# Moving the modulation dot products to the end of each feed-forward step on VectorE, in a two-layer hybrid transformer

**Profiler page.** How to read it: one execution, slowest core, us unless ns; L and a number is a source line. 1 busy time by engine, 2 the same in 40 slices (tenths; PEclk the granted TensorE clock), 3 DMA queues, 4 the chain that set the end, 5 groups by cost and what they waited for, 6 DMA issues and landing times.

```text
span 1617.5 us, 24053 instructions
## 1 busy us (share of the span) xinstructions
PE 1547.2 (96%) x10076; PEld 1271.0 (79%) x10076; DVE 878.4 (54%) x1385; ACT 639.8 (40%) x957; POOL 200.4 (12%) x172
## 2 busy tenths in 40 slices
PE   5999999998999999989999999999999899999998
PEld 3888777775557768778888888788988668989998
DVE  4387235644443225588745553687276474665553
ACT  5622243252533223443114322543345554554452
POOL 0000002223001110021002200000014301121130
PEclk9999999999999999999999999999999999999999
DMA  8231233131121143356555554131332323455552
GB/s 362 105 107 54 94 135 117 43 113 65 65 85 66 61 168 109 126 187 206 205 186 192 194 202 156 46 120 53 133 126 74 111 92 131 164 186 184 183 184 98
DMA packets 36588, 213.82 MB, mean 132 GB/s; under 512 B 3905, under 2 KB 7361, under 8 KB 12673
## 3 DMA queue, kind: packets, MB, share of 16 engines
q1 hardware_dynamic: 36480, 212.29, 37.2%
HBM read 210.18 MB, written 2.10 MB: 131 GB/s over the span
## 4 chain that ended last, share of the span: by engine, by line
PE 88%; DVE 5%; ACT 3%; issue 2%; DMA 1%; POOL 0%; SPq 0%; DVEq 0%; ACTq 0%; POOLq 0%
PE ps L544 10%; PE ps L1088 10%; PE ps L1089 10%; PE ps L1090 10%; PE ps L546 10%; PE ps L545 10%; PE ps L522 6%; PE ps L725 2%; PE ps L918 2%; PE ps L555 2%; PE ps L556 1%; PE ps L557 1%; PE ps L655 1%; PE ps L1033 1%; PE ps L656 1%
## 5 line engine op out<-in xcount | busy, mean ns | idle before, releaser
L546 PE MATMUL ps<-parts 128*128 128x512 f32 (+1 forms) x960 | 330.8, 345 | 0.0
L1090 PE MATMUL ps<-parts 128*128 128x512 f32 (+1 forms) x960 | 323.6, 337 | 0.0
L1088 PE MATMUL ps<-parts 128*128 128x512 f32 (+1 forms) x928 | 313.1, 337 | 4.0 <-DVE parts L1847 4.0
L1089 PE MATMUL ps<-parts 128*128 128x512 f32 (+1 forms) x928 | 313.0, 337 | 0.0
L1847 DVE TENSOR_TENSOR parts<-ring,parts 128x1024 fp32r<-128x1024 f32 x124 | 151.8, 1265 | 142.5 <-ACT parts L1400 142.5
L1400 ACT ACTIVATE parts<-ring 128x1024 fp32r<-128x1024 f32 x124 | 124.5, 1051 | 247.9 <-PE ps L1090 239.3
L546 PEld LDWEIGHTS ps<-parts 128*128 128x128 f32 x960 | 182.6, 190 | 22.9
L1090 PEld LDWEIGHTS ps<-parts 128*128 128x128 f32 x960 | 183.0, 191 | 19.2
L544 PE MATMUL ps<-parts 128*128 128x512 f32 (+1 forms) x544 | 193.7, 356 | 3.5 <-issue 1.7
L1088 PEld LDWEIGHTS ps<-parts 128*128 128x128 f32 x928 | 176.9, 191 | 22.7 <-issue 4.4
L1089 PEld LDWEIGHTS ps<-parts 128*128 128x128 f32 x928 | 176.9, 191 | 18.2
(11 more groups left out here) (282 smaller groups left out, 2413.4 us busy)
## 6 DMA issues: line engine op xcount, KB each, us to landing
ring<-in_w_ff SPq DMA_DIRECT2D x64, 1024.0 KB, 4.8
ring<-in_w_in SPq DMA_DIRECT2D x60, 1024.0 KB, 5.0
ring<-in_w_mod_rows SPq DMA_DIRECT2D x28, 1024.0 KB, 4.8
ring<-in_w_mod SPq DMA_DIRECT2D x12, 1024.0 KB, 4.8
arena<-in_w_mod SPq DMA_DIRECT2D x8, 1024.0 KB, 20.5
ring<-in_w_branch SPq DMA_DIRECT2D x32, 256.0 KB, 5.3
ring<-in_w_out SPq DMA_DIRECT2D x8, 1024.0 KB, 4.9
arena<-in_tables_rt SPq DMA_DIRECT2D x2, 1280.0 KB, 8.2
```

The lines of the kernel that those rows point to most:

```text
L546: last = pe.matmul(ps[0:m, 0:n], w_lo[:, k, c], x_hi[:, k, 0:n], start=False, stop=(k == KD - 1))
L1088: pe.matmul(ps[:, 0:nt], w_hi[:, k, c], x_hi[:, k, 0:nt], start=(k == 0), stop=False)
L1089: pe.matmul(ps[:, 0:nt], w_hi[:, k, c], x_lo[:, k, 0:nt], start=False, stop=False)
L1090: last = pe.matmul(ps[:, 0:nt], w_lo[:, k, c], x_hi[:, k, 0:nt], start=False, stop=(k == kt - 1))
```

**Starting point.**

| what | us |
|---|---|
| median of three runs | 1614.95 |
| the profiled execution | 1619.28 |
| its span | 1617.5 |
| PE busy | 1547.2 (96%) |
| DVE busy | 878.4 (54%) |
| ACT busy | 639.8 (40%) |
| POOL busy | 200.4 (12%) |
| feed-forward matmuls of layer 0 | from 660.67 to 1017.7 |

**Task.**

```
for l in range(2):
    mod     = silu(c)     @ w_mod[l] + b_mod[l]
    mod_ctx = silu(c_ctx) @ w_mod[l] + b_mod[l]
    sh1, sc1, g1, sh2, sc2, g2 = split(mod, 6)        # the same for mod_ctx
    o_lat, o_ctx = hybrid_mixer(modulate(x, ...), modulate(x_ctx, ...), ...)
    x = x + g1 * o_lat
    x = x + g2 * (square(relu(modulate(x, norm2_g[l], sh2, sc2) @ w_ff1[l])) @ w_ff2[l])
    # layer 0 does the same for the context tokens
```

**Modification.** In VectorE's program the two lines that call `dot` move from the middle of a feed-forward step to its end.

```
                     if kind == "ff1":
                         hidden(l, 2 * b)
-                    for key in extra(l, "ff", f - 1) if f else []:
-                        dot(key)
                     if 0 < f and f + 2 < FF_STEPS:
                         split_low(l, f + 2)
                     if kind == "ff1":
                         hidden(l, 2 * b + 1)
...
                         if half[0] and 1 < b < KD - 1 and l + 1 < DEPTH:
                             sum_square(l + 1, 0, b - 1)
+                    for key in extra(l, "ff", f - 1) if f else []:
+                        dot(key)
```

**Forecast.** TensorE was taken to bound the kernel before, at 10.88 us a step; the change closes a loop of 335.7 us against 282.9, 52.8 lost, less 4.8 won at its start: 1614.95 + 48 = 1663 us, range 1646 to 1680.

**After the run.** Slower: a run takes 3.7% more time than it did.

| | before | changed |
|---|---|---|
| median, us | 1615.24 | 1676.45 |
| lowest to highest (runs) | 1613.41 to 1619.28 (4) | 1672.46 to 1676.84 (4) |
| span of the profiled execution | 1617.5 | 1673.9 |
| feed-forward matmuls of layer 0, first to end | 357.1 (660.67 to 1017.72) | 415.6 (659.49 to 1075.12) |

The ratio is 1.037, with a 95% interval of 1.0344 to 1.0395: slower by 61 us, where 48 was forecast. It grew by 58.6 us, where the spans of the two profiled executions differ by 56.4; so the loss lies there.

The account below looks back on a forecast made before the run.

Parts of the forecast that it names:

- The loop: Layer 0 feed-forward: load, `split_high`, `split_low`, `hidden` or `residual`, dot, next load; each turn exceeds 10.88 us, 52.8 us lost.
- The load at 4.84 us: Weight load in each turn, issue to landing: 4.84 us, not slowed by the dot block's load right behind it.
- rival (b): Dot block's load right behind slows the weight load to 6.9 us: +55 more, 1718 us; chance 0.05.
- The ff2 turns: Turns of ff2 steps: 13.69 us with four dot instructions, 11.40 with two, 12.00 with `sum_square`.
- The ff1 turns: Turns of ff1 steps: 14.61 us with four dot instructions (steps 2 to 7), 12.32 with two (16 to 23).
- a meeting of square and dot: GpSimd's square of the next step's first tile may meet an ff1 step's last dot; up to 5 us, taken as 0.
- The start: Stall at block 3 goes, `split_high(4)` starts at 705.9, block 4 at 708.3 instead of 713.1: 4.8 us won.
- The end of the loop at block 30: Loop runs until `split_high(30)` at 1041.6, block 30 from 1044.0, two blocks to 1065.8, against 1017.7.
- The half clock at no cost: TensorE's half clock after idle gaps in long turns: at most 1 us comes of it, taken as 0.
- rival (d): TensorE's half clock adds 3.0 us to each of the 11 long turns: +33 more, 1696 us; chance 0.03.
- signs named beforehand: Changed trace: `split_high` waits for DMA in about 26 steps, TensorE for `split_low` nearly every step 4 to 30; end near 1066.

Follow-up runs that it names:

- e1: Changed kernel with each dot made one step earlier (step f makes dot f, not dot f - 1); 1612.66 us, ratio 0.9979 to the kernel before.
- e7: Changed kernel with each dot instruction over 128 of its 1024 columns; 1615.97 us, ratio 1.0008 to the kernel before.
- e8: Changed kernel with only the first half of each layer 0 feed-forward weight block loaded from block 4 on; 1651.65 us in one run.
- e4: Changed kernel with one more GpSimd wait, keeping its squares apart in layer 0; 1664.72 us, ratio 1.0309 to the kernel before.
- e3: Kernel before with all dots moved behind `split_low` but ahead of the second `hidden` or `residual`; 1663.29 us in one run.
- e2: Kernel before with only dot 0 moved, behind `split_low(3)` and ahead of the second `hidden`; 1611.41 us, ratio 0.9988.

**Why the prediction came out as it did.**

The direction, the place and the mechanism were right, and 1676 lies in the range; the size was short by 13 us. 10.5 of these are found in the part (58.6 against 48.1). The rest lies in how executions differ: the profiled one of before was 4.0 us above the median of its four runs, the changed one 0.4 us below its own.

1. **The loop**: right. e1 opens it without changing VectorE's order and the loss is gone; e7 and e8 shorten one member each, and the time falls by 60 and 25 us, where 66 and 25 were expected from the sum.
2. **The load at 4.84 us** with another right behind it: right, 4.8 measured; rival (b) didn't occur.
3. **The ff2 turns**: right, 149.7 us measured for 149.5.
4. **The ff1 turns**: this step failed, by 9.3 us. The second `hidden` was taken as 0.61 us start to start (0.69 busy), from a time when GpSimd had one square at a time. In the closed loop TensorE is ahead: the first tile of the next step is ready long before `split_high`, ScalarE handles both tiles back to back behind it, and GpSimd's two squares follow each other (the x2 row at 753.31). The second one runs against VectorE's `hidden` of 755.20, which grows to 1.44. The prediction saw a meeting of square and dot there, priced it at 0 to 5 us and took 0; it was `hidden` that was met, in 12 of the turns (5 of the first six ff1 turns, 7 of the eight), at 0.75 each. e4 shows it by taking it away. "SBUF — State Buffer" in the Trainium skill, section "Who interferes with whom", has the rule: a VectorE instruction with two SBUF inputs and a GpSimd instruction that reads SBUF exclude each other, and whichever starts second waits. The rows here agree: `hidden`, which reads two tiles, starts at 755.20, behind the first square, and is held by the second. They agree in e3 too, where a dot grows from 1.21 to 2.06.
5. **The start**: the mark was right. `split_high(4)` was put at 705.9; it came at 704.65 in an execution whose part began 1.18 us earlier. That is in part luck: the second square was priced on dot 0 at up to 0.8 us. In fact the dot kept its 4.6 us, and the second `hidden` of step 1 took 1.44 instead of 0.69. The sum is the same, but it was already the meeting that point 4 is about.
6. **The end of the loop at block 30**: wrong, though it hardly shows in the time. The turns of steps 24 to 27 don't bind; TensorE does, from block 24's last hidden tile on. The stretch ended at 1075.1, while the loop, from `split_high(30)` at 1049.91, would have given 1049.91 + 2.46 + 21.76 = 1074.1: 1.0 us apart by chance. The prediction followed only `split_low` to TensorE and left out that `hidden` moves behind a late `split_low` as well.
7. **The half clock at no cost, rival (d)**: nearly right. In the loop the clock fell at some of the waits only, and the idle time swallowed it; once, behind the wait at 995.85, it delayed TensorE by 2.5 us (79.3 - 76.8). Without it TensorE would have been done at 1072.7 and the loop, at 1074.1, would have set the end, so 1.0 us of it counts, the one of point 6. The rule that the prediction took from "TensorE: Matmul & The Clock Gate" in the Trainium skill, a wait that brings the half clock in every tile and is paid each time, didn't come out here: behind the wait of 2.52 us the granted clock was 1.00, behind that of 4.14 us 0.69, and the turns were set by another engine.

Of the signs named beforehand these held: `split_high` waits for the DMA, in 25 steps; the loads go out 0.4 us apart; the ff2 turns. These didn't: the ff1 turns of 14.6 and 12.3 us came out at 15.3 and 13.1, the part ended at 1075 and not near 1066, and TensorE waits for a `split_low` up to block 24 only, not to block 30.

**What to carry to other kernels.**

A slot ring turns a filler computation into a gate: the time at which it releases its slot opens the load of a later tenant, so before moving it, follow the release to the next thing that the same engine must do for that load, and see whether a loop closes that is longer than a step. Here a loop over one step cost in nearly every step; the same loop over two steps (e1) cost nothing, with the same instructions. And once the loop was the bound, the work of other engines bunched up: durations read while TensorE bound were too short where VectorE and GpSimd then met.

**What was not expected of the hardware.**

The duration of one and the same VectorE instruction depends on what GpSimd does at that moment: 0.69 or 1.44 us for 128x512, 1.21 or 2.06 for 128x1024. For the dots the prediction had counted this, for `hidden` it had not. Making GpSimd wait longer (e4) therefore gained 9.4 us. Two changes of order gained a little on the kernel before: e1 is at 0.9979 (0.9967 to 0.9992), and e2 shortens the part by 4.9 us in its trace, which its times, at 0.9988 (0.9972 to 1.0004), can't tell from no change.
